# Weight tensors stored by the host in blocks that are contiguous for each partition

**Trace summary.** How to read it: one execution, slowest core, us unless ns; L and a number is a source line. 1 busy time by engine, 2 the same in 40 slices (tenths; PEclk the granted TensorE clock), 3 DMA queues, 4 the chain that set the end, 5 groups by cost and what they waited for, 6 DMA issues and landing times.

```text
span 982.7 us, 11847 instructions; the slowest of 8 cores (973.2 to 982.7 us)
## 1 busy us (share of the span) xinstructions
PE 950.4 (97%) x4746; PEld 804.8 (82%) x4746; DVE 606.6 (62%) x801; ACT 385.0 (39%) x508; POOL 18.1 (2%) x28
## 2 busy tenths in 40 slices
PE   7997999999999999999999999999999999999986
PEld 6786888888888888887788888888889998678875
DVE  2798656657657666665333355433545866988775
ACT  4453332332332323323232326233334624686563
POOL 0400000000000000000000000000200000000000
PEclk7899999999999999999999999999999999999998
DMA  8302123123222321314898534440303420999990
GB/s 243 100 1 65 65 87 128 43 86 102 70 86 65 107 86 46 126 43 129 232 316 259 179 129 150 155 145 22 94 4 114 141 86 2 304 295 287 308 311 36
DMA packets 80199, 128.96 MB, mean 131 GB/s; under 512 B 3376, under 2 KB 58736, under 8 KB 80144
## 3 DMA queue, kind: packets, MB, share of 16 engines
q1 hardware_dynamic: 79648, 127.21, 42.0%
q0 software_dynamic: 352, 0.73, 0.2%
q10 hardware_dynamic: 144, 0.26, 0.1%
HBM read 116.13 MB, written 12.06 MB: 130 GB/s over the span
## 4 chain that ended last, share of the span: by engine, by line
PE 77%; DMA 10%; DVE 7%; ACT 2%; issue 2%; SPq 2%; ACTq 0%; DVEq 0%
PE ps L1659 37%; PE ps L1584 36%; DMA raw<-in_w_in 7%; DMA raw<-in_w_out 2%; DVE x_form L991 1%; PE ps L1780 1%; SPq L467 1%; DVE xt L1042 1%; DVE xt L1062 1%; PE ps L1696 1%; DMA hid_raw<-hid_rows 1%; DMA xt<-in_xt 1%; ACT x_form L602 1%; DVE w_cols L991 1%; DVE xt L985 1%
## 5 line engine op out<-in xcount | busy, mean ns | idle before, releaser
L1659 PE MATMUL ps<-x_form,w_forms 128*128 128x512 f32 x1680 | 382.9, 390 | 5.0 <-DVE xt L988 4.2
L1659 PEld LDWEIGHTS ps<-x_form,w_forms 128*128 128x128 f32 x1680 | 316.1, 188 | 71.8 <-DVE w_forms L991 5.8
L1584 PE MATMUL ps<-hid,w_forms 128*128 128x512 f32 x1056 | 241.4, 391 | 2.0 <-DVE xt L988 2.0
L1584 PEld LDWEIGHTS ps<-hid,w_forms 128*128 128x128 f32 x1056 | 199.3, 189 | 43.9 <-DVE xt L988 2.4
L602 ACT ACTIVATE w_forms<-w_sums 128x512 fp32r<-128x512 f32 x124 | 75.5, 624 | 198.5 <-DVE w_sums L1062 164.0
L991 DVE TENSOR_TENSOR hid<-hid_raw,hid 128x1024 fp32r<-128x1024 f32 x44 | 53.9, 1225 | 111.4 <-ACT hid L602 111.4
L988 DVE TENSOR_TENSOR xt<-ps,xt 128x512 f32<-128x512 f32 x100 | 68.8, 688 | 62.0 <-PE ps L1659 62.0
L991 DVE TENSOR_TENSOR w_forms<-w_sums,w_forms 128x512 fp32r<-128x512 f32 x124 | 84.6, 683 | 24.5 <-ACT w_forms L602 24.3
L602 ACT ACTIVATE hid<-hid_raw 128x1024 fp32r<-128x1024 f32 x44 | 46.5, 1058 | 122.1 <-PE ps L1584 122.1
L1584 PE MATMUL ps<-w_cols,xg 128*128 128x256 f32 x528 | 67.2, 284 | 0.5 <-DVE xg L994 0.5
L1584 PEld LDWEIGHTS ps<-w_cols,xg 128*128 128x128 f32 x528 | 65.3, 191 | 1.7 <-issue 0.7
(11 more groups left out here) (196 smaller groups left out, 889.2 us busy)
## 6 DMA issues: line engine op xcount, KB each, us to landing
raw<-in_w_in SPq DMA_DIRECT2D x44, 1024.0 KB, 10.7
hid_raw<-hid_rows SPq DMA_DIRECT2D x44, 512.0 KB, 4.6
hid_rows<-xt SPq DMA_DIRECT2D x11, 1024.0 KB, 11.3
w_sums<-in_w_out SPq DMA_DIRECT2D x44, 256.0 KB, 5.1
raw<-in_w_out SPq DMA_DIRECT2D x11, 1024.0 KB, 15.4
raw<-in_wm_in SPq DMA_DIRECT2D x9, 1024.0 KB, 5.8
xt<-in_xt SPq DMA_DIRECT2D x16, 256.0 KB, 9.8
xt<-in_xt SPq DMA_DIRECT2D x8, 512.0 KB, 12.1
```

Of the source, the lines that this page charges most:

```text
L1584: ins = pe.matmul(dst, w_of(a, k), x_of(b, k), start=first and k == ks[0] and (a, b) == PASSES[0], stop=last and k == ks[-1] and (a, b) == ...
L1659: ins = pe.matmul(dst, w_forms[:, s % RING, a, k, :], x_forms[i][:, b, k, :], start=i in (P1, P6, P5, P7) and k == 0 and (a, b) == PASSES[ ...
```

**Starting point.**

| | us |
|---|---|
| median of 3 runs (984.6 to 985.51) | 985.48 |
| the profiled execution | 984.6 |
| its span on the slowest core (core 4) | 982.7 |
| spans of the eight cores | 973.2 to 982.7 |

**Task.**

```python
x = x + 0.5 * swiglu(rmsnorm(x), w_ffn1_in, w_ffn1_out)    # FFN1, width 2816
x = x + mixer(rmsnorm(x), w_mix_in, w_mix_out)             # attention, pooling, short convolution
x = x + 0.5 * swiglu(rmsnorm(x), w_ffn2_in, w_ffn2_out)    # FFN2, width 2816
out = rmsnorm(x)
```

**Modification.** The host stores `w1_in`, `wm_in`, `wm_out`, `w2_in` and `w2_out` as blocks of 128 rows, one block for each load, and row p of a block holds all that partition p receives: 8 rows of 1 KB for a column load, 2 rows of 4 KB for a row load, one after the other, so 8 KB in one piece. The block with the second half of the values and the forget gate, which is 1056 bytes wide, becomes a tensor of its own, `wm_vf` (8.25 KB for each partition). `w1_out` stays as it was. In the kernel each load reads `w[g * P:(g + 1) * P, :]` into the flat raw buffer. The places in SBUF, their content, the order of the loads, the waits and every instruction of the other engines stay as they are.

```diff
--- before.py
+++ after.py
@@ -68,6 +68,9 @@
 
 (N_K0, N_VF, N_Q0, N_Q1, N_POOL, N_V0, N_CC, N_CH, N_CB, N_K1,
  N_FFN2) = range(11)
+MIX_PAIRS = (N_K0, N_Q0, N_Q1, N_POOL, N_V0, N_CC, N_CH, N_CB, N_K1)
+MIX_COLUMNS = {N_K0: COL_K, N_Q0: COL_Q, N_Q1: COL_Q + PAIR, N_POOL: COL_POOL, N_V0: COL_V,
+               N_CC: COL_CC, N_CH: COL_CH, N_CB: COL_CB, N_K1: COL_K + PAIR}
 OUT_CHUNKS = (4, 6, 0, 2)
 RING2 = 5
 WARM_UP = 11
@@ -112,7 +115,7 @@
             return "down", g
 
 
-def trunk(nc, xt_in, w1_in, w1_out, wm_in, wm_out, w_pool, w2_in, w2_out, vectors, inv_in,
+def trunk(nc, xt_in, w1_in, w1_out, wm_in, wm_vf, wm_out, w_pool, w2_in, w2_out, vectors, inv_in,
           key_mask, gain_in, out):
     with ExitStack() as ctx:
         def sem(name):
@@ -444,13 +447,14 @@
 
         @block.sync
         def _(sp):
-            def columns(w, col, width=PAIR):
-                return w.rearrange("(k p) f -> p k f", p=P)[:, :, col:col + width]
+            def columns(w, g):
+
+                return w[g * P:(g + 1) * P, :]
 
             def rows(w, chunk):
-                return w.rearrange("(c p) d -> p c d", p=P)[:, chunk:chunk + 2, :]
-
-            def load(n, src, chunks):
+                return w[chunk // 2 * P:(chunk // 2 + 1) * P, :]
+
+            def load(n, src):
                 dst, loaded, _ = raw_of(n)
                 late = n - N_FFN2 - EARLY2
                 if late >= RAW2:
@@ -464,13 +468,10 @@
                         wait(sp, output_done, used)
                 else:
                     wait(sp, weights_split, n - 1)
-                sp.dma_start(dst.rearrange("p (c f) -> p c f", c=chunks), src).then_inc(loaded, 16)
+                sp.dma_start(dst, src).then_inc(loaded, 16)
 
             def load_mix(n):
-                col = {N_K0: COL_K, N_VF: COL_V + PAIR, N_Q0: COL_Q, N_Q1: COL_Q + PAIR,
-                       N_POOL: COL_POOL, N_V0: COL_V, N_CC: COL_CC, N_CH: COL_CH, N_CB: COL_CB,
-                       N_K1: COL_K + PAIR}[n]
-                load(n, columns(wm_in, col, VALF if n == N_VF else PAIR), KD)
+                load(n, wm_vf if n == N_VF else columns(wm_in, MIX_PAIRS.index(n)))
 
             def load_x(half, k):
                 sp.dma_start(xt[:, k, tokens(half)], xt_in[k * P:(k + 1) * P, tokens(half)])\
@@ -478,8 +479,8 @@
 
             def load_columns(m, c):
 
-                sp.dma_start(raw[:, m % 2, 0:KD * PAIR].rearrange("p (k f) -> p k f", k=KD),
-                             columns(w1_in, c * PAIR + F * (m % 2))).then_inc(raw_loaded[m % 2], 16)
+                sp.dma_start(raw[:, m % 2, 0:KD * PAIR], columns(w1_in, c + GROUPS * (m % 2)))\
+                    .then_inc(raw_loaded[m % 2], 16)
 
             def store_hidden(c):
                 sp.wait_ge(hidden_ready, hidden_count(c))
@@ -509,9 +510,9 @@
             def load_ffn(base, n, w_in, w_out):
                 kind, g = pair_kind(n)
                 if kind == "down":
-                    load(base + n, rows(w_out, 2 * g), 2)
+                    load(base + n, rows(w_out, 2 * g))
                 else:
-                    load(base + n, columns(w_in, g * PAIR + (F if kind == "up" else 0)), KD)
+                    load(base + n, columns(w_in, g + (GROUPS if kind == "up" else 0)))
 
             for k in range(2):
                 load_x(0, k)
@@ -550,7 +551,8 @@
                 load_ffn(N_FFN2, n, w2_in, w2_out)
             sp.wait_ge(key_ready, 6)
             for i, chunk in enumerate(OUT_CHUNKS):
-                sp.dma_start(out_w[i][:, :, :], rows(wm_out, chunk)).then_inc(out_w_loaded[i], 16)
+                sp.dma_start(out_w[i].rearrange("p a d -> p (a d)"), rows(wm_out, chunk))\
+                    .then_inc(out_w_loaded[i], 16)
             for n in range(EARLY2, 3 * GROUPS):
                 load_ffn(N_FFN2, n, w2_in, w2_out)
             sp.wait_ge(out_ready, 1)
@@ -2011,11 +2013,29 @@
     heads[HEADS, :] = 1.0
     taps = np.asarray(inputs["conv_w"])[0].reshape(TAPS, 2, P).transpose(2, 1, 0).reshape(P, -1)
     x = np.asarray(inputs["x"])[0]
+
+    def by_partition(w):
+
+        n, rows, width = w.shape
+        return w.reshape(n, rows // P, P, width).transpose(0, 2, 1, 3).reshape(n * P, -1)
+
+    def column_pairs(w):
+        return by_partition(w.reshape(w.shape[0], -1, PAIR).transpose(1, 0, 2))
+
+    def row_pairs(w):
+        return by_partition(w.reshape(-1, PAIR, w.shape[1]))
+
+    wm = np.asarray(inputs["w_mix_in"])[0]
     shared = {
-        "w1_in": np.asarray(inputs["w_ffn1_in"])[0], "w1_out": np.asarray(inputs["w_ffn1_out"])[0],
-        "wm_in": np.asarray(inputs["w_mix_in"])[0], "wm_out": np.asarray(inputs["w_mix_out"])[0],
+        "w1_in": column_pairs(np.asarray(inputs["w_ffn1_in"])[0]),
+        "w1_out": np.asarray(inputs["w_ffn1_out"])[0],
+        "wm_in": np.concatenate([by_partition(wm[None, :, MIX_COLUMNS[n]:MIX_COLUMNS[n] + PAIR])
+                                 for n in MIX_PAIRS]),
+        "wm_vf": by_partition(wm[None, :, COL_V + PAIR:COL_V + PAIR + VALF]),
+        "wm_out": row_pairs(np.asarray(inputs["w_mix_out"])[0]),
         "w_pool": np.asarray(inputs["w_pool"])[0],
-        "w2_in": np.asarray(inputs["w_ffn2_in"])[0], "w2_out": np.asarray(inputs["w_ffn2_out"])[0],
+        "w2_in": column_pairs(np.asarray(inputs["w_ffn2_in"])[0]),
+        "w2_out": row_pairs(np.asarray(inputs["w_ffn2_out"])[0]),
     }
     cores = []
     for core in range(CORES):
```

**Predicted.** It took the tail's weight landings, up to load 30, to bound the kernel. Loads 6.6 us plus clock 0.8 us made 7.4 us off 984.6, so 977.2; forecast 978.0 us, range 973 to 984.

**Effect.** The kernel now needs 1.1% less time.

The changed kernel takes 974.62 us (median of 4 runs, 974.02 to 975.64) against 985.5 before: a ratio of 0.9894, 95% interval 0.9874 to 0.9913, so 10.9 us less. The execution profiled is one of 974.54 us with a span of 972.7.

The account below looks back on a forecast made before the run.

Parts of the forecast that it names:

- What bounded the kernel: In the FFN2 tail, the landing of load 30, copied by ScalarE at 955.70 us, sets the end.
- The price of a large piece: Tail's 33 loads up to load 30: at 317.5 GB/s they take 109.0 us, 6.6 us earlier (3.3 to 8.1).
- The prediction's own line: Straight line of packet time through 1 KB and 4 KB: 5.5 ns fixed per packet, 322 GB/s for 8 KB.
- The likeliest case: Tail loads land earlier, ScalarE still waits for some: 978.0 us, own range 975 to 982, chance 0.63.
- the first rival: TensorE becomes the tail's bound: 973.3 us, load 30 landing 12.7 us earlier, 336 GB/s needed; chance 0.13.
- The step from 4 to 8 KB: Rate of the tail's loads: lengthening pieces from 4 to 8 KB was given no gain.
- The ring: DMA queue in the tail: limits how far SyncE issues ahead, but engines don't run dry; cost 0.
- SyncE's issues: In the tail, SyncE may issue 8 KB loads faster and run further ahead; counted as 0.
- the stages before 832 us: FFN1 and mixer column loads ahead of the tail are off the chain: gain 0, times kept.
- The clock: TensorE's lowered clock after its last wait costs 1.7 us; half counted as gain, 0.8 us (0 to 1.7).
- The rules of the Trainium skill: About 358 GB/s per core would make TensorE the bound; 512 B for line rate would make the gain zero.
- Observables: Expected signs: packets from 80199 to near 29900, tail DMA share near 1.00, about 317 GB/s, fewer ScalarE waits.

Follow-up runs that it names:

- e10: The kernel before, with FFN2's loads 12 to 32 fetching half of their bytes (output wrong); lowest time 971.7 us, ratio 0.9958 (0.986 to 1.006).
- e3: Changed kernel with w2_out and wm_out back in the old layout (4 KB row pieces, column loads still 8 KB); 0.9897 of the kernel before.
- e8: Changed kernel with FFN2's column loads as contiguous blocks, two 4 KB pieces for each partition; one time that counts, 973.8 us.
- e2: Changed kernel with w2_in, w2_out and wm_out back in the old layout, only w1_in and wm_in in blocks; 1.0011 of the kernel before.
- e7: Changed kernel with FFN2's column loads as contiguous blocks, four 2 KB pieces for each partition; 0.9933 of the kernel before, 975.7 us at best.

**Why the prediction was right, and where it was off.**

- **What bounded the kernel** held: the tail's column landings, behind ScalarE's fixed order. e10 reaches the floor of the changed kernel with fewer bytes alone.
- **The price of a large piece** was the step that failed. The prediction took 317.5 GB/s for the 33 loads, with 322 as its upper end; they run at 337. The two windows behind it were poor stand-ins. In 480:520, where the pieces are the same before and after, the changed kernel again stays far under 337, at 12.19 MB in 98.4% of 40 us, 310 GB/s. The window is a mix, and its rate was taken for that of 4 KB: apart by size, queue 1 of core 4 before moved its 2 KB packets there at 290 GB/s and its 4 KB packets at 329 (core 1 after: 263 and 329), which is also what 4 KB packets have in e3 and e8 (329 and 330). The prediction's own line, through 294 at 1 KB and 329 at 4 KB, gives 390 ns and 336 GB/s for 8 KB (an estimate from these rows), within 0.5% of what came. The other window, 836:846, is the first 10 us of the stream: core 1 after has 279 GB/s at 0.91 there with 8 KB pieces, 307 while moving.
Queue 1 of core 1 of the changed kernel in 480:520, against the earlier trace rows:

```profile
q1 hardware_dynamic: 4098, 12.19, 98.4%
```

- **The likeliest case** was therefore not the one that came. It forecast 7.4 us from the loads and the clock, with TensorE still waiting; what happened is the first rival, given 0.13. That rival's time was 973.3 against 974.62 measured, its floor 12.8 us on core 4 against 12.0. The 0.8 us are the pace of a group, read as 8.57 us from one pair of gates and 8.68 over seven. It asked too much of the DMA: landings 12.7 us earlier, 336 GB/s, where 10.5 us (123.0 to 112.5) and about 329 were enough. The time lies within the range only because the range was drawn to hold this rival; the sum that gave 978.0 has no part in that.
- **The step from 4 to 8 KB** was rightly counted as nothing for the stream, by e3 and e8, though both sizes were set too low. **The ring, SyncE's issues and the stages before 832 us** were rightly at 0: by the share of 0.98 in the tail, by e10 and by e2.
- **The clock** was half counted (0.8 us). All of it came. From the copy of load 30 to the end core 4 takes 982.7 - 955.70 = 27.0 us before, with 0.74 granted in 960:965; core 6 of e7, which also copies load 30 on landing but has a granted clock of 1.00 from there to its last matmul, takes 968.5 - 942.99 = 25.5. Cores 2, 5, 6 and 7 of the kernel before had 1.00 and 25.5 us as well, so only some cores lost this time, core 4 among them. So of the 12.0 us on core 4, 1.5 are the clock and 10.5 the landings.
- **The rules of the Trainium skill.** The Trainium skill (HBM Reference, Specifications (TRN2)) gives about 358 GB/s for each of two cores, and by it the case that came would hold. The tail's loads stay somewhat below that figure, at 337 to 339 GB/s. TensorE's need did not hold them there: the engines moved for 99% of 846:940, and a row load landed 21.6 us (median) after its issue, where 1 MB alone takes 3.1 us at 337, so others stood ahead of it. The Trainium skill (DMA: Bandwidth & Descriptors, Specifications) puts the smallest transfer for line rate at 512 B. The runs disagree: by size, 1 KB packets ran at 292 to 299 GB/s, 2 KB at 315, and 8 KB alone at 338 to 340.
The row loads of the changed kernel in its page:

```profile
raw<-in_w_out SPq DMA_DIRECT2D x11, 1024.0 KB, 21.6
```

- **Observables**: 29895 packets, as counted ahead; the share stays near 1.00 with hardly a wait, which the prediction had not considered: it expected a share below 1 in that case. A full DMA row alone doesn't say who is the bound.

**What to carry to other kernels.**

Where a stage's DMA row stands at 9 and the landings are on the chain, look at the packet sizes: here column loads in pieces of 1 KB cost the stream 8% of its rate against 4 KB (308 and 335 GB/s), and a layout made by the host gave that back for nothing; pieces of 4 KB sufficed, and 2 KB nearly. Read a size's price from packets of that size alone: a window's rate is that of its mix. And work out the floor of the next bound first: here about 329 GB/s against 299, so a rate 10% higher was worth all there was, and anything above it nothing.

**What the runs showed of the hardware.**

The rate while moving depended on the length of a packet and not on its place: 308 GB/s for the mix of 1 KB columns and 8 KB rows, with the 1 KB pieces within one contiguous megabyte or 22 KB apart in a tensor, and 337 to 339 with 8 KB pieces next to each other or 176 KB apart. By size, packets ran at 292 to 299 GB/s (1 KB), 315 (2 KB), 313 to 330 (4 KB) and 330 to 353 (8 KB; 338 to 340 with no other size beside them). Whether short pieces slow long ones that share the queue stays open: 4 KB rows had 313 and 321 GB/s among 1 KB columns and 329 among 8 KB ones, but 8 KB rows had 330 and 351 among 1 KB columns, on both sides of the 338.
